# A hybrid S5, attention and MoE block: input parameters first in the queue, the last expert batches in other rooms, one value projection moved

## The chip, the cores and the metric

The kernel runs on one core of a Trainium2 chip. The metric is device time in microseconds, from first to last work on the core. The engines are TensorE (PE), VectorE (DVE), ScalarE (ACT), GpSimd (POOL) and SyncE (SP). SP issues nearly all DMAs, in program order on one queue; ACT issues a few on its own.

## The reference

One layer on 256 tokens of width 1024, all in float32:

```python
hn = rms_norm(h, g_mix)
u, q, k, v = split(hn @ w_in, 4)                   # 512 columns each
y_ssm = s5_mixer(u, ...)                           # 32 groups of 16 channels, 64 complex states, GELU, GLU
q, k = rms_norm per head of 64
y_att = stick_breaking_attention(q, k, v)          # 8 heads, strictly causal
h = h + concat(rms_norm(y_ssm), rms_norm(y_att)) @ w_out
h = h + moe_ffn(rms_norm(h))                       # 64 experts of width 256, top 8 within 4 of 8 groups, one shared expert
```

In the stick-breaking attention A[t,s] = sigmoid(z_ts) times the product over s<j<t of (1 - sigmoid(z_tj)), with z = q.k/8. It is computed with sums of logs: softplus of the scores, and a matmul with a triangle of -1 that adds them up onto the scores in PSUM; one exponential of the sum gives the weights. Each expert is silu(x w1) * (x w3), times the gate, times w2.

## The kernel before

**Front (0 to about 170 us).** SP loads x turned for the u, q, k, v projections, the weights w_in in four parts, and x in two other layouts. ACT issues three small DMAs ahead of its own work (L1150 to L1152): `gains` (the norm gains and the GLU bias), `lam_in` (the S5 parameters) and the skip term. DVE and ACT first work on the S5 parameters (exponentials, range reduction, sines), and both scale x by its gain, tile by tile, into `hnC` (L1147 and L1377). GpSimd copies each scaled tile into another token order (`hnT`, L601). PE projects u from `hnC`, then q and k from `hnT`. DVE goes on with the S5 matrices in `products` (L1465), with `rsqrt_of_mean` of the token sums ahead of the first of them; its result scales what ACT evacuates from PSUM.

PE's program behind the q and k projections is: the S5 kernel K, `project_v(0)` (the values of the first 128 tokens, 8 matmuls), the transposes of the normalised q and k (L730), the scores of head pairs 0 and 1, the first half of `project_v(1)`, and then for each pair m: `add_logs(2m)`, in pair 1 the second half of `project_v(1)`, parts of the S5 output, `add_logs(2m+1)`, the attention values of the pair before, the scores of the pair two on. ACT evacuates the value tiles with `evac_v(0)` and `evac_v(1)`: the first before it evacuates the transposes, the second between the weights of head 1 and the logs of head 4. SP and ACT run their own programs and meet PE by semaphores.

**Experts (170 to 636 us).** The experts go through in batches of four (two, if wide). Eight experts are fixed ahead of the routing, the others are ordered by token count, which the kernel finds out: wide ones, plain ones, small ones, and extra passes for those that overflow 32 slots. In this run there are 18 batches, 0 to 17: the 13 of `FIRST_BATCHES` with rooms written out by hand (`AT13`, `AT2`), plain batches 13, 14 and 15, and small batches 16 and 17. Before batch 16's down projection the shared expert is added in the combine. A small batch has 32 slots for all tokens in one, so four experts take 32 of PE's columns each.

Weights live in rooms: seven of 2 MB for w1 and w3 (`room13`), six of 1 MB for w2 (`room2`). A plain batch in the loop uses the home rooms 5, 0, 1, 2 and 0 to 3. SP waits on `up_done` (2 per batch) and `down_done` (2 per batch) before it loads into a room again. From batch 13 on only the home rooms are in use; rooms 3, 4 and 6 and w2 rooms 4 and 5 are last used in batch 12. For batch 16 `load_batch` runs once more; for batch 17 `load_last` loads every weight in two halves.

On PE a batch is (L1080): up projection of two experts (`up`), `combine` of the batch before (matmuls that scatter its outputs back to tokens), `turn_slots`, up of the other two, `turn` of the activations, `gather_slices` for the next batch, `down`. Small batches inside the hand-written part use `up_all`, which interleaves four experts and stands ahead of the combine. Batch 16 is a small batch whose number isn't known when the program is built, and takes the branch with `up` in two pairs. Batch 17 takes `combine`, then `up_all` in two halves of k.

PE's matmuls and its q, k, v work all carry line L647, the turns L1016, the slot transposes L1043. SP's w13 loads are L332, w2 loads L335, the last batch's L355 and L361.

Of the kernel before, what the change touches and what calls it, by code (L numbers as in the profile page):

```python
# [14 lines left out]
D = 1024  # L15
# [5 lines left out]
L = 8  # L21
# [31 lines left out]
HOME13, HOME2 = (5, 0, 1, 2), (0, 1, 2, 3)  # L53
assert N_LAST == 2 and N_FIRST == len(AT13) == len(AT2) and FIRST_PLAIN <= N_FIRST < N_NORMAL - 1
# [24 lines left out]
def build(nc, I, out):  # L79
    ctx = ExitStack()  # L80
    with ctx:
# [18 lines left out]
        small = sb("small", 512)  # L100
        ps = [ctx.enter_context(nc.psum_tensor(f"bank{i}", [128, 512], FP32)) for i in range(8)]

# [22 lines left out]
        lam_in = par(3 * PR)  # L125
        lam_re, li, ls = (lam_in[:, PR * i:PR * i + PR] for i in range(3))
# [80 lines left out]
        def rooms_of(before, loads, table, home):  # L207
# [29 lines left out]
        gains = sm(2 * KT + 14)  # L237
# [35 lines left out]
        names = """xT_in x_in nat_in params_in d_in gains_in bc_in wu_lo wu_hi wq_in wk_in wv_in wo_in glu_in last13_in last_in sh_in fifth_in wr_in bias_in  # L273
# [30 lines left out]
        def _(sp):  # L304
            sp.dma_start(xT, I["x_turned"].rearrange("p (k t) -> p k t", k=KT)).then_inc(S["xT_in"], 16)
# [41 lines left out]
            def load_last(experts_of, before):  # L347

                for part in range(2):
                    for p in range(NPAIR):  # L350
                        if part == 0:
                            sp.wait_ge(S["up_done"], before * NPAIR + (p + 1))
                        for e in (2 * p, 2 * p + 1):
                            s, w = HOME13[e], slice(2048 * part, 2048 * part + 2048)
                            sp.dma_start(room13[s][:, w], w13v[bass.ds(experts_of[e], 1)].rearrange("o p w -> (o p) w")[:, w]).then_inc(  # L355
                                S["last13_in"] if part == 0 else w13_in[s], 16)
                sp.wait_ge(S["down_done"], before * 2 + 2)
                for hf in range(2):
                    for e in range(EB):
                        s, w = HOME2[e], slice(1024 * hf, 1024 * hf + 1024)  # L360
                        sp.dma_start(room2[s][:, w], w2v[bass.ds(experts_of[e], 1)].rearrange("o p w -> (o p) w")[:, w]).then_inc(  # L361
# [207 lines left out]
            load_batch(listed(SMALL_AT + N_AHEAD * EB), x_before + 1)  # L569
            load_last(listed(EB + (SMALL_AT + N_AHEAD * EB)), x_before + 2)  # L570
# [74 lines left out]
        def _(pe):  # L645
# [75 lines left out]
            pe.wait_ge(S["wv_in"], 16)  # L721
            project_v(0)

# [253 lines left out]
            def up(it, p, before, kind, loads=None):  # L977
# [5 lines left out]
                if isinstance(before, int) and before == 0 and p == 1:  # L983
                    pe.wait_ge(S["fifth_in"], 16)
                for k in range(KT):
                    for i in range(2):
# [3 lines left out]
                        else:  # L990
                            rows, bank = slice(64 * i, 64 * i + 64), ps[p]
                        last = mm(bank[rows, :], xTg[:, k, 32 * e:32 * e + 32] if kind == "small" else xTg[:, k, 64 * e:64 * e + 64],
                                  w13[i][:, k, :], k == 0, k == KT - 1)
                last.then_inc(S["up_done"], 1)

            def up_all(it, before, loads=None, last_batch=False):
# [915 lines left out]
```

## Time and profile before

| | us |
|---|---|
| three timed runs | 637.69, 641.45, 641.45 (median 641.45) |
| profiled execution | 639.36 |
| its span, first to last instruction | 636.4 |
| PE busy | 589.5 (93%) |
| DVE busy | 250.6 (39%) |
| ACT busy | 133.4 (21%) |
| mean DMA rate over the span | 354 GB/s |

The span is what the views of the trace cover, the 2.96 us around it belong to the execution. Busy time of an engine is not its share in what bounds the end: that is read from the waits. Times in the rows are from the span's start.

### The profile page before, as it was taken

What the parts mean: (1) busy time and instruction counts of PE and PEld (TensorE: products, weight loads), DVE (VectorE), ACT (ScalarE), POOL (GpSimd) and SP (SyncE); (2) the same over time, 40 slices, a digit from 0 to 9 for tenths busy, and PEclk for the clock granted to TensorE, in tenths of its full rate; (3) what the DMA queues carried; (4) which work ended last, traced back from release to release, by engine and by line L of the source; (5) the groups of instructions that cost most, each with busy time, mean ns of one, the idle gap of its engine ahead of it and who ended that gap; (6) DMA issues with size and microseconds to landing.
All of it is one profiled execution on the core that took longest, in us unless ns stands there. A gap on an engine that the chain in (4) does not pass through costs nothing.

```text
span 636.4 us, 9908 instructions
## 1 busy us (share of the span) xinstructions
PE 589.5 (93%) x3954; PEld 268.2 (42%) x3954; DVE 250.6 (39%) x674; ACT 133.4 (21%) x288; POOL 17.7 (3%) x48
## 2 busy tenths in 40 slices
PE   2999779999999996899889999999999999999885
PEld 1455446656544433434424434343443434343321
DVE  3999972347751313331322423322231423311211
ACT  3342555204222101102101202020211202020101
POOL 5000011000000000000000000000000000000000
PEclk9999899999999999999998999999999999999989
DMA  8934354995389999999999999899999999999594
GB/s 351 410 131 168 61 120 176 427 400 199 128 286 424 427 422 399 429 430 423 426 423 423 423 429 422 347 421 426 421 429 420 430 420 430 420 427 419 228 392 152
DMA packets 27821, 224.97 MB, mean 354 GB/s; under 512 B 6640, under 2 KB 6640, under 8 KB 9968
## 3 DMA queue, kind: packets, MB, share of 16 engines
q1 hardware_dynamic: 27312, 224.05, 86.2%
q8 instruction: 31, 0.51, 0.3%
q10 hardware_dynamic: 464, 0.30, 0.2%
q14 instruction: 14, 0.11, 0.0%
HBM read 222.11 MB, written 1.05 MB: 351 GB/s over the span
## 4 chain that ended last, share of the span: by engine, by line
PE 74%; DVE 13%; DMA 9%; ACT 2%; issue 1%; SPq 0%; ACTq 0%; POOL 0%; DVEq 0%
PE bank L647 71%; DMA ring<-in_e_w 5%; DVE ring L1374 4%; DVE reg_c L1374 3%; DMA wreg<-in_e_w 2%; PE bank L1016 1%; DMA ring<-in_lam 1%; PE bank L730 1%; DVE wreg L1374 1%; DVE small L1374 1%; SPq L361 0%; DVE reg_d L1377 0%; PE bank L1043 0%; DVE ring L1380 0%; DVE ring L1377 0%
## 5 line engine op out<-in xcount | busy, mean ns | idle before, releaser
L647 PE MATMUL bank<-ring,wreg 128*32 128x512 f32 (+1 forms) x1312 | 256.6, 599 | 3.9 <-DMA ring<-in_e_w 1.5
L647 PE MATMUL bank<-wreg 128*32 128x512 f32 (+4 forms) x393 | 128.6, 585 | 2.9 <-DMA ring<-in_e_w 2.8
L647 PEld LDWEIGHTS bank<-ring,wreg 128*32 128x32 f32 (+1 forms) x1312 | 72.9, 119 | 109.8 <-issue 108.7
L647 PE MATMUL bank<-reg_ab,wreg 128*64 128x512 f32 (+2 forms) x208 | 79.7, 571 | 3.6 <-DMA ring<-in_e_w 2.7
L647 PE MATMUL bank<-wreg,reg_ab 128*128 128x512 f32 (+1 forms) x192 | 76.6, 546 | 0.0
L1374 DVE TENSOR_TENSOR acc<-acc,bank 128x512 f32<-128x512 f32 x68 | 46.8, 688 | 67.0 <-PE bank L647 65.9
L1374 DVE TENSOR_TENSOR wreg<-wreg,bank 128x256 f32<-128x256 f32 x28 | 11.8, 420 | 146.1 <-ACT wreg L1301 146.1
L647 PE MATMUL bank<-reg_d 128*128 128x512 f32 x136 | 63.3, 604 | 1.0 <-DVE reg_d L1811 1.0
L1147 ACT ACTIVATE reg_d<-bank 128x512 f32<-128x512 f32 (+1 forms) x46 | 22.0, 479 | 193.5 <-PE bank L1043 100.6
L647 PEld LDWEIGHTS bank<-wreg 128*32 128x32 f32 (+4 forms) x393 | 35.4, 124 | 41.1 <-issue 40.0
L647 PE MATMUL bank<-side,reg_c 128*128 128x128 bf16 x768 | 50.0, 223 | 0.4 <-ACT wreg L1147 0.3
L647 PE MATMUL bank<-side,wreg 128*32 128x512 f32 (+1 forms) x130 | 49.9, 588 | 0.0
L1811 DVE COPY reg_d<-bank 128x512 f32<-128x512 f32 x27 | 18.7, 692 | 75.7 <-PE bank L647 75.7
L647 PEld LDWEIGHTS bank<-side,reg_c 128*128 128x128 bf16 x768 | 46.3, 100 | 2.9 <-ACT wreg L1147 2.4
L647 PEld LDWEIGHTS bank<-wreg,reg_ab 128*128 128x128 f32 x192 | 33.1, 190 | 32.1 <-issue 31.7
L1301 ACT ACTIVATE wreg<-bank 128x256 f32<-128x256 f32 x28 | 10.7, 383 | 160.3 <-PE bank L647 160.3
L647 PE MATMUL bank<-wreg,reg_d 128*128 128x512 f32 (+1 forms) x96 | 33.7, 507 | 11.3 <-DVE reg_d L1377 11.3
L1377 DVE TENSOR_SCALAR wreg<-bank,small 128x256 f32<-128x256 f32 (+1 forms) x68 | 26.6, 433 | 38.5 <-PE bank L647 38.5
L647 PEld LDWEIGHTS bank<-reg_ab,wreg 128*64 128x64 f32 (+2 forms) x208 | 25.8, 138 | 37.5 <-issue 36.7
L647 PEld LDWEIGHTS bank<-reg_d 128*128 128x128 f32 x136 | 24.5, 189 | 39.0 <-issue 39.0
L1147 ACT ACTIVATE wreg<-bank,small 128x256 f32<-128x256 f32 (+1 forms) x68 | 26.0, 433 | 16.1 <-PE bank L647 16.1
L647 PEld LDWEIGHTS bank<-wreg,reg_d 128*128 128x128 f32 x96 | 16.2, 198 | 26.3 <-issue 14.5
(187 smaller groups left out, 378.8 us busy)
## 6 DMA issues: line engine op xcount, KB each, us to landing
ring<-in_e_w SPq DMA_DIRECT2D x37, 2048.0 KB, 16.8
ring<-in_e_w SPq DMA_DIRECT2D x50, 1024.0 KB, 14.1
wreg<-in_e_w SPq DMA_DIRECT2D x14, 2048.0 KB, 18.4
reg_ab<-in_e_w SPq DMA_DIRECT2D x8, 2048.0 KB, 14.4
side<-in_e_w SPq DMA_DIRECT2D x8, 1024.0 KB, 16.4
wreg<-in_e_w SPq DMA_DIRECT2D x8, 1024.0 KB, 15.0
wreg<-in_w_in SPq DMA_DIRECT2D x3, 2048.0 KB, 23.3
wreg<-in_w_out SPq DMA_DIRECT2D x1, 4096.0 KB, 13.9
```

Of the source, the lines that this page charges most:

```text
L647: return nc.tensor.matmul(out_, lhsT, rhs, start=start, stop=stop, **kw)
L730: last = nc.tensor.transpose(ps[2 + n][:, 256 * m + 128 * a:256 * m + 128 * a + 128], qk[:, a, c0:c0 + 128], ident[:, :])
L1016: last = nc.tensor.transpose(ps[p][:, 128 * j:128 * j + 128], av[:, j, :], ident[:, :])
L1147: return nc.scalar.activation(out_, in_, ACT.Copy, scale=scale)
L1301: nc.scalar.activation(silu_o[p], ps[p][:, 0:256], ACT.Silu).then_inc(S["silu_done"], by)
L1374: return nc.vector.tensor_tensor(out_, a, b, op)
L1377: return nc.vector.tensor_scalar(out_, a, s1, s2, op0, op1)
L1811: nc.vector.tensor_copy(y_s[:, a, 512:1024], ps[y_bank(a) + 1][:, :]).then_inc(S["y_dve"], by)
```

## The change

Five edits.

1. `gains` and `lam_in` become one tensor `first_in` of 78 columns, loaded by one DMA that SP issues first of all. The two DMAs on ACT's queue and the semaphore `gains_in` go.
2. In `products` for `Et` the inverse square root of the token sums (`token_scales`) runs after the first three products, not ahead of them.
3. `project_v(0)` stands behind the scores of pairs 0 and 1, and the halves of `project_v(1)` in pairs 0 and 1 of the loop, between the two `add_logs`. ACT's `evac_v(0)` stands behind the logs of heads 0 to 3.
4. Expert 7, second of batch 1's second pair, is loaded into room 0 in two halves; the first is issued once half of batch 0's first up projection is done (`up_part`).
5. The last two batches have rooms of their own, `END13` and `END2`: batch 16 rooms 3, 6, 4, 5 (w2: 4, 5, 0, 1), batch 17 rooms 0, 1, 2, 3 (w2: 2, 3, 4, 5). `load_end` issues all their loads. Both use `up_all`, batch 16 ahead of the combine. Of batch 17 only room 3 and w2 rooms 4 and 5 are loaded in halves.

```diff
+END13, END2 = ((3, 6, 4, 5), (0, 1, 2, 3)), ((4, 5, 0, 1), (2, 3, 4, 5))
...
+            sp.dma_start(first_in[:, :], I["first"]).then_inc(S["params_in"], 16)
             sp.dma_start(xT, I["x_turned"].rearrange("p (k t) -> p k t", k=KT)).then_inc(S["xT_in"], 16)
...
+            def load_end(one, two, plain):
+
+                end = plain + 1
+                sp.wait_ge(S["up_done"], N_FIRST * NPAIR)
+                load13(3, one[0])
+                load13(6, one[1])
+                load13(4, one[2])
+                sp.wait_ge(S["down_done"], N_FIRST * 2)
+                load2(4, one[0])
+                load2(5, one[1])
+                sp.wait_ge(S["up_done"], plain * NPAIR + 1)
+                load13(5, one[3])
+                load13(0, two[0])
+                sp.wait_ge(S["up_done"], plain * NPAIR + 2)
+                load13(1, two[1])
+                load13(2, two[2])
+                sp.wait_ge(S["down_done"], plain * 2 + 2)
+                load2(0, one[2])
+                load2(1, one[3])
+                load2(2, two[0])
+                load2(3, two[1])
+                sp.wait_ge(S["up_done"], end * NPAIR + 2)
+                w13 = w13v[bass.ds(two[3], 1)].rearrange("o p w -> (o p) w")
+                sp.dma_start(room13[3][:, 0:2048], w13[:, 0:2048]).then_inc(S["last13_in"], 16)
+                sp.dma_start(room13[3][:, 2048:4096], w13[:, 2048:4096]).then_inc(w13_in[3], 16)
+                sp.wait_ge(S["down_done"], end * 2 + 2)
...
-            pe.wait_ge(S["wv_in"], 16)
-            project_v(0)
...
             scores_of_pair(1)
-            project_v(1, range(0, 4))
+            pe.wait_ge(S["wv_in"], 16)
+            project_v(0)
...
                 add_logs(2 * m)
-                if m == 1:
-                    project_v(1, range(4, KT))
+                if m < 2:
+                    project_v(1, range(4 * m, 4 * m + 4))
...
+            sp.wait_ge(S["up_part"], 1)
+            sp.dma_start(room13[0][:, 0:2048], w13v[EB + 3, :, 0:2048]).then_inc(S["part_in"], 16)
             sp.wait_ge(S["up_done"], 1)
-            load13(0, EB + 3)
+            sp.dma_start(room13[0][:, 2048:4096], w13v[EB + 3, :, 2048:4096]).then_inc(w13_in[0], 16)
...
-                elif kind == "small" and isinstance(before, int):
-                    up_all(it, before, loads)
+                elif kind == "small":
+                    up_all(it, before, loads, end)
...
-            batch(x_before + 1, "small", then="small", shared=True, loads=x_loads + 1)
-            batch(x_before + N_LAST, "small", "small", None, loads=x_loads + N_LAST)
+            batch(x_before + 1, "small", then="small", shared=True, loads=x_loads + 1, end=0)
+            batch(x_before + 2, "small", "small", None, loads=x_loads + 1, end=1)
```

How the instructions stand before, on PE around the first sum of logs (bank 7 is the second value tile, bank 6 the first; `reg_d,ring` are the sums of logs, `reg_c` alone the scores):

```order
L647 MATMUL bank4<-reg_c 128x128
L647 MATMUL bank5<-reg_c 128x128
L647 MATMUL bank7<-wreg,reg_ab 128x512 x4
L647 MATMUL bank2<-reg_d,ring 128x256
L647 MATMUL bank2<-reg_d,ring 128x128 x2
L647 MATMUL bank3<-reg_d,ring 128x256
L647 MATMUL bank3<-reg_d,ring 128x128 x2
```

And now, in the same place:

```order
L671 MATMUL bank4<-reg_c 128x128
L671 MATMUL bank5<-reg_c 128x128
L671 MATMUL bank6<-wreg,reg_ab 128x512 x8
L671 MATMUL bank2<-reg_d,ring 128x256
L671 MATMUL bank2<-reg_d,ring 128x128 x2
L671 MATMUL bank7<-wreg,reg_ab 128x512 x4
L671 MATMUL bank3<-reg_d,ring 128x256
L671 MATMUL bank3<-reg_d,ring 128x128 x2
```

Eight matmuls of the first value tile stand where four of the second did, and these four stand between the sums of heads 0 and 1.

On SP, the loads of batch 16 before, behind the loop over the plain batches (`reg_ab` is room 5, `ring` rooms 0 to 3; ISA rows are waits and address registers):

```order
L332 ISA [waits up_done]
L332 DMA reg_ab<-in_e_w13 128x4096
L332 ISA
L332 DMA ring<-in_e_w13 128x4096
L340 REGISTER_ALU
L332 ISA [waits up_done]
L332 DMA ring<-in_e_w13 128x4096
L332 ISA
L332 DMA ring<-in_e_w13 128x4096
L335 ISA [waits down_done]
L335 DMA ring<-in_e_w2 128x2048
```

And now (`wreg` 128x4096 is room 6, then room 4; `side` and `wreg` 128x2048 are w2 rooms 4 and 5):

```order
L340 DMA ring<-in_e_w13 128x4096
L340 ISA
L340 DMA wreg<-in_e_w13 128x4096
L340 ISA
L340 DMA wreg<-in_e_w13 128x4096
L343 ISA
L343 DMA side<-in_e_w2 128x2048
L343 ISA
L343 DMA wreg<-in_e_w2 128x2048
L365 ISA
L340 ISA
L340 DMA reg_ab<-in_e_w13 128x4096
```

Three w13 loads and two w2 loads now stand ahead of the one into room 5, which is the fourth that batch 16's up projection reads.

## Rows read from the trace of the kernel before

**Rows 1.** The page's slices: GB/s in each of 40 slices of 15.9 us

```profile
GB/s 351 410 131 168 61 120 176 427 400 199 128 286 424 427 422 399 429 430 423 426 423 423 423 429 422 347 421 426 421 429 420 430 420 430 420 427 419 228 392 152
```

**Rows 2.** Timeline of all engines, first 16 us: start, duration, engine, instruction, count

```profile
0.81 0.41 SPq L305 DMA_DIRECT2D ring<-in_x_turned  x1
...
9.93 1.69 ACT L1147 ACTIVATE reg_d<-ring,small 128x256 f32<-128x256 f32 x4
...
10.91 1.91 DVE L1377 TENSOR_SCALAR reg_d<-ring,small 128x256 f32<-128x256 f32 x4
...
11.33 4.49 POOL L601 COPY reg_ab<-reg_d 128x256 f32<-128x256 f32 x8 [5.71 <-DVE reg_d L1377]
...
13.72 2.13 DVE L1377 TENSOR_SCALAR ring<-ring 128x16 f32<-128x16 f32 x1
```

**Rows 3.** DMA issues: queue, count, size, us to landing (x_turned; issued 1.27; parameters)

```profile
ring<-in_x_turned SPq DMA_DIRECT2D x1, 1024.0 KB, 5.3
...
wreg<-in_w_in SPq DMA_DIRECT2D x1, 1024.0 KB, 7.5
...
ring<-in_lam ACTq DMA_DIRECT2D x1, 24.0 KB, 7.7
```

**Rows 4.** Timeline of PE and ACT, 60 to 98 us; in brackets idle before, its releaser

```profile
63.30 7.13 PE L647 MATMUL bank<-wreg,reg_ab 128*128 128x512 f32 x16
72.93 3.58 PE L730 MATMUL bank<-ident,reg_ab 128*128 128x128 f32 x16 [2.49 <-DVE reg_ab L1374]
...
78.79 3.70 PE L647 MATMUL bank<-wreg,reg_ab 128*128 128x512 f32 x8
82.33 1.92 PE L647 MATMUL bank<-reg_d,ring 128*128 128x256 f32 x12
...
86.47 1.14 PE L647 MATMUL bank<-reg_d,ring 128*128 128x256 f32 x6 [0.43 <-POOL reg_d L607]
...
91.09 0.69 ACT L1147 ACTIVATE reg_c<-bank,small 128x512 f32<-128x512 f32 x1 [6.02 <-PE bank L647]
```

**Rows 5.** Windows: us, PE, PEld, DVE, ACT, POOL busy, granted clock, DMA share, GB/s

```profile
73.00:74.00 1.00, 1.00 (x5) 1.00 (x6) 1.00 (x2) 0.66 (x1) 0.00 (x0) 0.50 0.00 0
...
252.00:254.00 2.00, 2.00 (x24) 0.78 (x20) 0.00 (x0) 0.00 (x0) 0.00 (x0) 1.00 0.99 414
...
616.00:618.00 2.00, 2.00 (x16) 0.76 (x12) 0.00 (x0) 0.00 (x0) 0.00 (x0) 0.50 0.95 311
```

**Rows 6.** Timeline of PE, 235 to 325 us: three waits

```profile
241.91 0.50 PE L1016 MATMUL bank<-ident,wreg 128*128 128x128 f32 x2 [2.30 <-DVE wreg L1374]
...
251.69 0.59 PE L647 MATMUL bank<-wreg 128*32 128x512 f32 x1 [2.80 <-DMA ring<-in_e_w]
...
321.91 0.63 PE L647 MATMUL bank<-ring,wreg 128*32 128x512 f32 x3 [1.46 <-DMA wreg<-in_e_w]
```

**Rows 7.** DMA issues at 249.09, 544.85 and 571.88, one each: us to landing

```profile
ring<-in_e_w SPq DMA_DIRECT2D x1, 1024.0 KB, 5.0
...
ring<-in_e_w SPq DMA_DIRECT2D x1, 1024.0 KB, 12.2
...
ring<-in_e_w SPq DMA_DIRECT2D x1, 1024.0 KB, 11.1
```

**Rows 8.** Timeline of PE, 570 to 627 us: batches 16 and 17

```profile
570.99 0.59 PE L647 MATMUL bank<-reg_ab,wreg 128*32 128x512 f32 x1
...
588.67 7.06 PE L647 MATMUL bank<-ring,wreg 128*32 128x512 f32 x32
596.80 0.51 PE L1016 MATMUL bank<-ident,wreg 128*128 128x128 f32 x2 [1.07 <-DVE wreg L1374]
...
600.14 3.64 PE L647 MATMUL bank<-ring,wreg 128*32 128x512 f32 x32
...
614.92 0.59 PE L647 MATMUL bank<-reg_ab,wreg 128*32 128x512 f32 x1 [2.70 <-DMA ring<-in_e_w]
...
625.84 1.92 PE L647 MATMUL bank<-ring,wreg 128*32 128x512 f32 x16 [1.50 <-DMA ring<-in_e_w]
```

More of the change, by code:

```diff
@@ L99, in build @@
         ident = sb("ident", 128)
-        small = sb("small", 512)
+        small = sb("small", 480)
         ps = [ctx.enter_context(nc.psum_tensor(f"bank{i}", [128, 512], FP32)) for i in range(8)]
+        GAINS = 2 * KT + 14
+        first_in = sb("first_in", GAINS + 3 * PR)
+        gains = first_in[:, 0:GAINS]
         taken = {}
@@ L205, in weights2, with rooms_of @@
             return slot2[s], w2_in[s], li * 16 + 16
-        def rooms_of(before, loads, table, home):
+        def rooms_of(before, loads, table, home, end=None):
+            if end is not None:
+                again = set(sum(table is AT13 and END13[:end] or table is AT2 and END2[:end] or (), ()))
+                return [loads + (times(table, s) + LOADS_BEHIND - N_FIRST + 1) if s in home else times(table, s) + (s in again)
+                        for s in (END13 if table is AT13 else END2)[end]], (END13 if table is AT13 else END2)[end]
             it = 0 if before is None else before + 1
@@ L358, in load_last @@
                 for hf in range(2):
-                    for e in range(EB):
-                        s, w = HOME2[e], slice(1024 * hf, 1024 * hf + 1024)
-                        sp.dma_start(room2[s][:, w], w2v[bass.ds(experts_of[e], 1)].rearrange("o p w -> (o p) w")[:, w]).then_inc(
+                    for s, e in ((4, two[2]), (5, two[3])):
+                        w = slice(1024 * hf, 1024 * hf + 1024)
+                        sp.dma_start(room2[s][:, w], w2v[bass.ds(e, 1)].rearrange("o p w -> (o p) w")[:, w]).then_inc(
@@ L993, in up, with up_all @@
                                   w13[i][:, k, :], k == 0, k == KT - 1)
+                    if before is None and p == 0 and k == KT // 2 - 1:
+                        last.then_inc(S["up_part"], 1)
                 last.then_inc(S["up_done"], 1)
[L996 to L998 removed]
+            def up_all(it, before, loads=None, end=None):
+                li, slots = rooms_of(before, loads, AT13, HOME13, end)
                 w13, arrived, count = zip(*(weights13(li[e], slots[e]) for e in range(EB)))
[L1000 to L1001 removed]
+                for e in range(EB):
+                    if end != 1 or slots[e] != 3:
+                        pe.wait_ge(arrived[e], count[e])
+                    else:
+                        pe.wait_ge(S["last13_in"], 16)
                 for k in range(KT):
[L1003 to L1005 removed]
+                    if k == KT // 2 and end == 1:
+                        pe.wait_ge(arrived[3], count[3])
                     for e in range(EB):
@@ L1017, in turn, with down @@
                 last.then_inc(S["t_done"], by)
-            def down(it, a, before, kind, loads=None):
-                li, slots = rooms_of(before, loads, AT2, HOME2)
+            def down(it, a, before, kind, loads=None, end=None):
+                li, slots = rooms_of(before, loads, AT2, HOME2, end)
                 w2, arrived, landed = zip(*(weights2(li[i], slots[i]) for i in range(EB)))
@@ L1078, in down_and_combine_last, with batch @@
                         mm(ps[y_bank(a) + hf][:, :], PT[:, a, :], y_s[:, 0, 512 * hf:512 * hf + 512]).then_inc(S["comb_mm"], 1)
-            def batch(before, kind="plain", was="plain", then="plain", shared=False, loads=None):
+            def batch(before, kind="plain", was="plain", then="plain", shared=False, loads=None, end=None):
                 it = 0 if before is None else before + 1
@@ L1126, in batch @@
                         pe.wait_ge(S["acc_added"], before * 4 + (2 * a + 2))
-                    down(it, a, before, kind, loads)
+                    down(it, a, before, kind, loads, end)
             count_extras()
@@ L1240, in _ @@
             exp_log(3)
+            evac_v(0)
             for h in range(NH):
```

63 lines of the change are left out of this document (21 added, 42 removed).

## The prediction

> **What bounds the kernel now.** Four views were read, in this order: the page's slices, the timeline of the first 100 us, the DMA issues with their times to landing, and the timeline of the last 80 us. The slices [rows 1] show a DMA queue that moves 420 to 430 GB/s in nearly every slice from 191 us to 588 us. TensorE (PE) is as full there, so weights and matmuls are neck and neck; who waits for whom changes by stage. The first 100 us are a chain of small work. The transfer of the S5 parameters, small as it is, lands 7.7 us after its issue [rows 3], and VectorE (DVE) scales its first x tile only at 10.91, behind the work on them; PE, like GpSimd, starts on that tile at 11.3 [rows 2]. From 13.72 DVE works almost without a break until q and k are normalised, and PE sits idle for 2.49 us before 72.93 waiting for that [rows 4]. In the middle two waits for weights stand out, 2.80 and 1.46 us [rows 6], and at the end PE waits 1.07 us before 596.80, 2.70 before 614.92 and 1.50 before 625.84 [rows 8].
>
> **Part 1, parameters in front.** The profiled execution took 639.36 us, its span 636.4 with 2.96 around it. All shifts below are against it.
> x_turned is issued at 0.81 [rows 2] and lands 5.3 us later, at 6.1; the first half of the u weights is issued behind it, at 1.27, and lands 7.5 us later, at 8.8 [rows 3]. The new transfer goes ahead of both in SP's queue and costs them one issue slot, 0.41 us for such a DMA (six later input transfers too): 6.5 and 9.2. It is small and first in its queue, so I take it to be there before x_turned. Then DVE starts on x at 6.5 and not at 10.91, 4.4 us earlier. GpSimd's eight copies (4.49 us) start 0.4 us behind it and end at 11.4 instead of 15.82. That end is what counts: the 16-column DVE operation issued at 13.72 takes 2.13 us and ends with the last copy [rows 2]. So the DVE chain moves by 4.4 us. If it hung on ScalarE's (ACT) two sines instead, it would move by 3.4, from ACT's x copies at 9.93 to 6.5 [rows 2].
> This is where the Trainium skill bears (SBUF — State Buffer, "Who interferes with whom"): a DVE instruction in a mode that uses both ports is fully blocked while a GpSimd instruction holds the shared pair. The 2.13 us agree with it. By that page the shift is 4.4, without it 3.4.
> PE starts when the u weights are there, 9.2, 2.1 us earlier. The inverse square root of the token sums moves three DVE products later; both orders have the same DVE work, and its readers (u evacuations, needed before the transposes some 10 us on) keep cover. If that cover went it would cost the 2.4 us of those small operations.
>
> **Part 2, the first value projection moved.** In the old place it takes 7.13 us from 63.30 [rows 4]. With part 1 that would be 61.2 to 68.3, and q and k are normalised at 72.93-4.4 = 68.5: in its old place it hides in an idle PE and costs nothing. Moved, PE idles about 7.3 us before 68.5, then transposes and scores end at 78.79-4.4 = 74.4, and now the whole projection (16 records at 0.43 us, 6.9 us) stands ahead of the first sum of logs. Before, that sum followed the half projection at 82.33 with no wait [rows 4], so its inputs are ready 4.4 us earlier and it really queues behind the projection. From the scores' end to the end of the last value projection there were 91.05-78.79 = 12.26 us. Now: 12.26 + 6.9, less 0.43 for the GpSimd wait that is covered, less about 0.3 because one exponential and not two stands before the third pair's scores = 18.4. It ends at 74.4+18.4 = 92.8, 1.8 us later than before. ACT stands behind it: it waited 6.02 us for the same event at 91.09 and has the logs of heads 4 to 7 queued behind that evacuation [rows 4]. So attention and all that follows move by **+1.8** (+2.8 with the 3.4 shift).
> The clock in the transposes is already at half (1.2 of 2.4 GHz) after the 2.49 us of idle [rows 5]; a longer idle changes nothing there.
>
> **Part 3, expert 7 in two halves.** The first MB is issued when half of the first up matmuls are done, 3.5 us before 180.74, in a queue that moves only 286 GB/s in that slice [rows 1]. A MB takes 2.45 us at 428 GB/s; the stream gains 2.1 of it (0.35 I take as lost beside the neighbour in the queue). The first DMA wait, 2.80 us before 251.69 [rows 6], falls to about 0.7. But the stream then has nothing to move: its next issue, at 249.09, waits for a down projection that hasn't moved, and lands 5.0 us later whatever came before, which is about what a MB takes on an empty queue [rows 7]. Of the gain the stream keeps 0.25 us, my estimate from that row. PE now runs 2.1 us ahead into the next wait, the one for room 6 before 321.91 [rows 6], and waits 1.46+2.1-0.25 = 3.3 there. Net -0.25. But will the clock fall in a wait of 3.3 us? It fell after 2.49 and after 2.70, and not after 2.80: 252 to 254 ran at full clock [rows 5]. A fallen spell is dear: the 16 transposes from 72.93 ran 3.58 us at half clock [rows 4, 5], so 1.8 of it is the clock's. I take the fall as likelier, 1.8-0.25: **+1.5**. Bounds: -2.1 if the gain stays, +1.5.
> Here the Trainium skill speaks against the change (TensorE: Matmul & The Clock Gate, "HAM oscillation — how this bites in real kernels"): a DMA wait long enough makes the following matmuls run cold. By that page one long wait is dearer than two short ones, +1.5; without it this part is -0.25. The trace agrees in two of three gaps.
>
> **Part 4, the end.** Batch 16 no longer uses rooms 5, 0, 1, 2 in two pairs but 3, 6, 4, 5 at once. The loads are issued in the order 3, 6, 4, then both w2, then 5. That issue may come earlier, but the queue is full: batch 15's last load, issued at 544.85, lands at 557.1; 10 MB further on, the load issued at 571.88 lands at 583.0 [rows 7]. Room 5 of the new order is exactly the tenth MB (3x2 + 2x1 + 2). All four rooms are now waited for at the first matmul, which stood at 570.99 and needed only two [rows 8]. PE waits 583.0-571.0 = 12.0 us, and then runs at half clock for such a spell: +1.8.
> Against that: four experts of 32 columns run beside each other (32 records in 3.64 us, where two beside each other take 7.06), so both ups take 7.2 instead of 14.1: -6.9. The 1.07 wait before batch 16's turn becomes the 2.30 that a batch of this form shows before 241.91 [rows 6], since silu and product now follow the sums of the batch before: +1.2. Batch 17's waits go, since its rooms are issued a batch earlier: -2.7, -1.5, and -1.8 for the half clock behind the first [rows 5]. Sum +12.0+1.8-6.9+1.2-6.0 = **+2.1**. If the queue keeps 430 GB/s without a pause, 10 MB (a MB here is 1,048,576 bytes) take 24.4 us, the wait is 10.5 and the sum +0.6.
>
> **Sum.** 1.8+1.5+2.1 = +5.4: 644.8 us against the profiled 639.36. The median of the runs shown, 641.45, lies 2.1 above that execution and the lowest run 1.7 below it; I stay with the sum. Own range: 639.7 (1.8-2.1+0.6) to 645.9 (2.8+1.5+2.1).
>
> **Rivals.**
> *The end loads come in time.* Then the 12.0 and the 1.8 behind it are not paid, and the end is 2.1-13.8 = -11.7: 639.36+1.8+1.5-11.7 = 631 us. For it: the three free rooms have been idle since batch 12. Against it: the queue is in order and full, and SP reaches these loads only after the loop [rows 1, 7].
> *The small transfer doesn't lead.* The moved projection costs 6.9-0.7 = 6.2 whatever happens; the shift of the DVE chain pays for it. The parameters landed 7.7 us after issue before [rows 3]. If the new one does so it is there at 8.5, not at 8.96, DVE moves by 0.4 and the front costs +5.8: 639.36+5.8+1.5+2.1 = 649 us, slower by over 1%. It decides as soon as the shift is under 3.4 us with the rest as forecast. For it: the traffic of x and weights behind it on the same engines. Against: it is issued first.
> *Nothing in the middle.* The clock holds in the 3.3 us wait and the queue doesn't pause: 1.8-0.25+0.6 = +2.2, 641.5 us.
>
> **How the numbers follow.** Forecast 0.50, nothing in the middle 0.15, small transfer late 0.23, loads in time 0.12. One per cent, 6.4 us, is about what a measurement of this kernel can tell from no change. Slower by over 1% gets the late transfer and a little of the forecast's upper end, 0.26; faster by over 1% the loads in time, 0.12; the rest 0.62. The range takes the late transfer in and leaves most of the fast case out: 636 to 650.
>
> **What would show it.** Part 1: DVE's first x tile near 6.5, GpSimd's copies ending near 11.4. Part 2: an idle of about 7 us before the q and k transposes near 68.5, ACT's evacuation of the second value tile near 92.8. Part 3: a wait under 1 us near 253 and one of about 3.3 near 323, with the clock at half behind it. Part 4: a wait of 10 to 12 us for a w13 load before batch 16, the ups in about 7 to 9 us, no DMA wait in batch 17. A wait under 6 us there, or none before the transposes, makes the prediction wrong.

## The result and the profile after

| | before | changed |
|---|---|---|
| median of 7 runs, us | 640.12 | 646.36 |
| lowest, highest | 637.69, 641.45 | 644.06, 647.04 |
| ratio, 95% interval | | 1.0086 (1.0064 to 1.0109) |
| profiled execution, its span | 639.36, 636.4 | 646.36, 644.4 |

The changed kernel is slower by 0.9%. Between the two profiled executions the span grew by 8.0 us. First the slices of the changed kernel, each now 16.1 us (PE's granted clock, then GB/s); they answer to [rows 1]:

```profile
PEclk9999699999999999899998999999999999996999
...
GB/s 349 403 212 116 58 31 188 403 424 204 106 323 424 428 420 367 429 432 421 425 425 428 419 430 412 353 425 411 422 432 418 429 426 427 419 424 429 420 190 65
```

The clock has two dips to 6 tenths, in slice 5 and in the fourth slice from the end. The queue no longer has a gap in its last ten slices, except at the very end, yet that bought no time. The timeline of all engines, start of the program, answers to [rows 2]:

```profile
0.80 0.40 SPq L312 DMA_DIRECT2D first_in<-in_first  x1
1.25 0.42 SPq L313 DMA_DIRECT2D ring<-in_x_turned  x1
...
1.47 3.51 POOL L616 MEMSET ring<- 128x4096 f32 x1
...
2.82 2.32 DVE L1400 TENSOR_SCALAR ring<-first_in 128x16 f32<-128x16 f32 x1 [1.75 <-DMA first_in<-in_first]
...
6.80 1.90 DVE L1400 TENSOR_SCALAR reg_d<-ring,first_in 128x256 f32<-128x256 f32 x4
7.22 4.51 POOL L625 COPY reg_ab<-reg_d 128x256 f32<-128x256 f32 x8 [1.58 <-DVE reg_d L1400]
...
9.76 1.99 DVE L1400 TENSOR_SCALAR ring<-ring 128x16 f32<-128x16 f32 x1
```

The parameters are there at 2.8, two microseconds after their issue and not 7.7 [rows 3]. DVE's first x tile starts at 6.80, 4.11 earlier than before, and GpSimd's copies end at 11.73, 4.09 earlier. Next PE from 58 to 99 us, with ACT's evacuation of the second value tile; this answers to [rows 4]:

```profile
58.74 2.00 PE L671 MATMUL bank<-ring 64*16 64x128 f32 x128
68.87 3.67 PE L751 MATMUL bank<-ident,reg_ab 128*128 128x128 f32 x16 [8.12 <-DVE reg_ab L1397]
73.32 2.93 PE L671 MATMUL bank<-reg_c 64*128 64x256 f32 x16 [0.78 <-ACT reg_c L1173]
76.18 7.54 PE L671 MATMUL bank<-wreg,reg_ab 128*128 128x512 f32 x16
83.56 1.04 PE L671 MATMUL bank<-reg_d,ring 128*128 128x256 f32 x6
84.43 3.60 PE L671 MATMUL bank<-wreg,reg_ab 128*128 128x512 f32 x8
...
91.32 3.60 PE L671 MATMUL bank<-wreg,reg_ab 128*128 128x512 f32 x8
...
98.57 0.92 PE L671 MATMUL bank<-reg_c 64*128 64x256 f32 x8 [1.98 <-ACT reg_ab L1248]
...
94.96 0.69 ACT L1173 ACTIVATE reg_c<-bank,small 128x512 f32<-128x512 f32 x1 [5.52 <-PE bank L671]
```

PE is idle for 8.12 us ahead of the transposes, which start 4.06 earlier than before. The whole projection of the first tile stands from 76.18, and the second tile's ends at 94.92 (91.32 and 3.60). The scores took 1.58 us before (the row at 77.28) and take 2.93 now: windows show why (us, PE, PEld, DVE, ACT, POOL busy, granted clock, DMA share, GB/s).

```profile
69.00:70.00 1.00, 1.00 (x6) 1.00 (x7) 1.00 (x2) 0.00 (x0) 0.00 (x0) 0.50 0.00 0
73.00:74.00 1.00, 0.68 (x4) 0.59 (x6) 0.94 (x4) 0.98 (x2) 0.00 (x0) 0.50 0.29 39
...
586.00:588.00 2.00, 1.09 (x8) 0.46 (x12) 0.00 (x0) 0.00 (x0) 0.00 (x0) 0.50 0.98 418
...
609.00:612.00 3.00, 2.27 (x19) 2.21 (x20) 0.67 (x3) 0.64 (x2) 0.00 (x0) 0.59 1.00 418
...
269.00:271.00 2.00, 2.00 (x22) 2.00 (x20) 0.52 (x2) 0.84 (x2) 0.00 (x0) 0.50 0.92 389
```

The granted clock is 0.50 in the transposes (69 to 70) and in the scores (73 to 74), so the scores now run at 1.2 GHz too; before, only the transposes did. Stretches behind 586, 609 and 269 us also run at half clock, the second of them only in part (0.59). The middle and the end of PE's timeline, which answer to [rows 6] and [rows 8]:

```profile
245.79 0.51 PE L1043 MATMUL bank<-ident,wreg 128*128 128x128 f32 x2 [2.30 <-DVE wreg L1397]
254.35 0.59 PE L671 MATMUL bank<-wreg 128*32 128x512 f32 x1 [1.58 <-DMA ring<-in_e_w]
...
325.84 0.63 PE L671 MATMUL bank<-ring,wreg 128*32 128x512 f32 x3 [1.57 <-DMA wreg<-in_e_w]
...
586.91 1.03 PE L671 MATMUL bank<-ring,wreg 128*32 128x512 f32 x1 [11.78 <-DMA reg_ab<-in_e_w]
...
609.73 0.70 PE L1043 MATMUL bank<-ident,wreg 128*128 128x128 f32 x2 [2.31 <-DVE wreg L1397]
610.22 4.32 PE L671 MATMUL bank<-side,reg_c 128*128 128x128 bf16 x48
...
622.90 7.07 PE L671 MATMUL bank<-ring,wreg 128*32 128x512 f32 x64
...
632.15 0.62 PE L671 MATMUL bank<-ring,wreg 128*32 128x512 f32 x2 [0.58 <-ACT wreg L1173]
```

Batch 16 waits 11.78 us for room 5. The DMA issue of that load says how it stood in the queue (answering to [rows 7]; issued at 556.39; last figure: us to landing):

```profile
reg_ab<-in_e_w SPq DMA_DIRECT2D x1, 2048.0 KB, 30.4
```

It lands at 586.8. Batch 17 has no wait for a DMA left.

### The profile page after: what moved, and what is told of

It reads as the page before. It is cut to its first block, busy times and chain, and to the rows that moved or that the text cites. A ratio compares the mean times of both kernels' runs of the same rounds, so it can differ in the third digit from the quotient of the medians.

```text
span 644.4 us, 9890 instructions
## 1 busy us (share of the span) xinstructions
PE 587.7 (91%) x3954; PEld 271.2 (42%) x3954; DVE 252.1 (39%) x674; ACT 133.4 (21%) x288; POOL 17.7 (3%) x48
## 4 chain that ended last, share of the span: by engine, by line
PE 73%; DVE 12%; DMA 10%; issue 2%; ACT 1%; SPq 1%; DVEq 0%; ACTq 0%
PE bank L671 70%; DMA reg_ab<-in_e_w 5%; DVE ring L1397 4%; DVE reg_c L1397 3%; DMA ring<-in_e_w 2%; DMA wreg<-in_e_w 2%; PE bank L1043 1%; DMA ring<-in_x_turned 1%; DVE wreg L1397 1%; PE bank L751 1%; SPq L389 1%; DVE small L1397 1%; PE bank L1070 0%; DVE ring L1403 0%; DVE side L1397 0%
## 5 line engine op out<-in xcount | busy, mean ns | idle before, releaser
L671 PE MATMUL bank<-ring,wreg 128*32 128x512 f32 (+1 forms) x1264 | 250.3, 597 | 14.3 <-DMA reg_ab<-in_e_w 11.8
L671 PE MATMUL bank<-wreg 128*32 128x512 f32 (+4 forms) x441 | 145.5, 600 | 1.7 <-DMA ring<-in_e_w 1.6
L671 PEld LDWEIGHTS bank<-ring,wreg 128*32 128x32 f32 (+1 forms) x1264 | 71.4, 119 | 124.9 <-issue 123.9
L671 PE MATMUL bank<-reg_ab,wreg 128*64 128x512 f32 (+2 forms) x192 | 73.5, 575 | 0.9 <-DVE reg_ab L1637 0.9
L671 PE MATMUL bank<-side,wreg 128*32 128x512 f32 (+1 forms) x146 | 57.1, 588 | 0.0
L671 PEld LDWEIGHTS bank<-wreg 128*32 128x32 f32 (+4 forms) x441 | 39.2, 124 | 39.8 <-issue 38.7
L671 PE MATMUL bank<-side,reg_c 128*128 128x128 bf16 x768 | 52.8, 230 | 0.1
L671 PEld LDWEIGHTS bank<-side,reg_c 128*128 128x128 bf16 x768 | 49.3, 104 | 2.4 <-ACT wreg L1173 1.7
L1836 DVE COPY reg_d<-bank 128x512 f32<-128x512 f32 x27 | 18.7, 691 | 75.7 <-PE bank L671 75.7
L1400 DVE TENSOR_SCALAR wreg<-bank,first_in 128x256 f32<-128x256 f32 (+1 forms) x68 | 26.6, 433 | 41.1 <-PE bank L671 41.1
L1173 ACT ACTIVATE wreg<-bank,first_in 128x256 f32<-128x256 f32 (+1 forms) x68 | 25.9, 432 | 17.9 <-PE bank L671 17.9
## 6 DMA issues: line engine op xcount, KB each, us to landing
ring<-in_e_w SPq DMA_DIRECT2D x48, 1024.0 KB, 18.7
```

Of the source, the lines that this page charges most:

```text
L671: return nc.tensor.matmul(out_, lhsT, rhs, start=start, stop=stop, **kw)
L1173: return nc.scalar.activation(out_, in_, ACT.Copy, scale=scale)
L1400: return nc.vector.tensor_scalar(out_, a, s1, s2, op0, op1)
L1836: nc.vector.tensor_copy(y_s[:, a, 512:1024], ps[y_bank(a) + 1][:, :]).then_inc(S["y_dve"], by)
```

## The experiments

Two marks cut each profile into three stretches that can be compared between runs: PE's scores of pair 3, which follow a wait of 1.97 or 1.98 us for ACT (94.70 before), and the last of the middle's 2.30 us waits for DVE (335.13 before). A = up to the first, B = between, C = from the second to the span's end.

| run | edits | A | B | C | median us | ratio to before (95%) |
|---|---|---|---|---|---|---|
| before | none | 94.70 | 240.4 | 301.3 | | |
| changed | 1 to 5 | 98.57 | 240.5 | 305.3 | 646.36 | 1.0086 (1.0064 to 1.0109) |
| changed, again | 1 to 5 | 98.91 | 242.5 | 302.6 | 645.9 | 1.0096 (1.0063 to 1.0129) |
| front_params | 1, 2 | 90.51 | 242.6 | 299.8 | 636.57 | 0.995 (0.9922 to 0.9978) |
| value_moved | 3 | 103.11 | 245.1 | 300.9 | 651.26 | 1.0145 (1.009 to 1.0199) |
| half_load | 4 | 94.72 | 240.2 | 300.9 | 639.79 | 1.0015 (0.9987 to 1.0044) |
| end_rooms | 5 | 94.70 | 243.3 | 304.0 | 642.88 | 1.0051 (1.0026 to 1.0075) |
| value_back | 1, 2, 4, 5 | 90.61 | 244.2 | 304.1 | 637.91 | 0.9955 (0.9931 to 0.9979) |
| value_twice | 1 to 5, filled idle | 95.58 | 242.8 | 303.7 | 643.26 | 1.0054 (1.0028 to 1.008) |
| end_pairs | 5, pairs | 94.74 | 242.8 | 297.9 | 637.29 | 0.9953 (0.9924 to 0.9983) |
| best | 1, 2, 5, pairs, order | 90.57 | 241.8 | 293.9 | 630.18 | 0.9846 (0.9806 to 0.9886) |
| best, again | the same | 90.10 | 245.5 | 295.0 | 630.36 | 0.9843 (0.98 to 0.9887) |
| best_half | the same and 4 | 89.90 | 244.3 | 293.8 | 629.97 | 0.9825 (0.9784 to 0.9867) |
| late_memset | 1, 2, clearing moved | 94.06 | 241.2 | 300.9 | 637.98 (one execution) | |

A to C are from one profiled execution each, the medians and ratios from all timed runs. "Pairs" and "order" are explained at end_pairs and best. A repeats within 0.8 us wherever the front is the same, C within 2.8 wherever the end is. B goes from 240.2 to 245.5 with no relation to any edit. So the front can be read from one profile. The end takes several, though its groups don't overlap: 299.8 to 301.3 with the old end, 302.6 to 305.3 with the changed one. The middle can't be read from one profile.

**Parameters in front (front_params).** The kernel before with

```diff
+sp.dma_start(first_in[:, :], I["first"]).then_inc(S["params_in"], 16)
...
-act.dma_start(gains, I["gains"]).then_inc(S["gains_in"], 16)
-act.dma_start(lam_in, I["lam"]).then_inc(S["params_in"], 16)
...
+products(EtV, ..., L, False, token_scales)
```

Expected: 

> The kernel before with edits 1 and 2 alone (one parameter transfer in front, the token scales three products later). Theory: the parameter transfer is what held the chain up to the q and k transposes, the chain moves by the 4.1 us that the changed kernel showed, nothing later takes it back. The value projection in its old place then fills PE until about 68.3, PE waits under 1 us before the transposes at 68.8, the clock does not fall there, and they run 2.1 us instead of 3.6: 4.1 to 5.6 us less than before, 634 to 636 us. Rival: what the front gives, the weight stream takes back in the expert stage, because its first loads do not move: within 1 us of before, 639.

Measured: -0.5%. PE's timeline:

```profile
62.08 7.13 PE L650 MATMUL bank<-wreg,reg_ab 128*128 128x512 f32 x16
69.05 1.91 PE L733 MATMUL bank<-ident,reg_ab 128*128 128x128 f32 x16
72.37 1.58 PE L650 MATMUL bank<-reg_c 64*128 64x256 f32 x16 [1.40 <-ACT reg_c L1150]
...
90.51 0.92 PE L650 MATMUL bank<-reg_c 64*128 64x256 f32 x8 [1.98 <-ACT reg_ab L1226]
```

The value projection runs straight into the transposes, which take 1.91 us at full clock (granted clock 1.00 from 69 to 71) where they took 3.58. ACT, now late with q and k, takes part of that back (1.40 against 0.78). A is 4.2 us shorter. In this profile the first wait for weights in the experts, 4.35 us, is 1.6 longer than before; over the timed runs 0.5% is left, 3.2 us, so not all of the front's gain arrives at the end. Edits 1 and 2 were run only together; the earlier x tile (rows above) belongs to edit 1, what edit 2 gives or costs by itself is not shown.

**Value projection moved (value_moved).** The kernel before with

```diff
-project_v(0)                        # ahead of the q and k transposes
...
-project_v(1, range(0, 4))
+project_v(0)                        # behind scores_of_pair(1)
...
-if m == 1:
-    project_v(1, range(4, KT))
+if m < 2:
+    project_v(1, range(4 * m, 4 * m + 4))
```

and ACT's evacuation moved with it. Expected: 

> The kernel before with edit 3 alone (value projections behind the scores). Theory: the projection leaves an idle PE and stands in the chain: 6.2 us by the prediction's sum. The idle before the transposes grows from 2.49 to about 9.6 us, and the clock stays at half through transposes and scores, which costs 1.4 more: +7.6 us, 647. Rival 1: the length of the idle changes nothing in the clock: +6.2, 645.6. Rival 2: the order among the pairs of heads wins back part, because ACT has logs to work on meanwhile: +3 to +4, 643.

Measured: +1.45%, four runs. PE's timeline:

```profile
72.92 3.67 PE L727 MATMUL bank<-ident,reg_ab 128*128 128x128 f32 x16 [8.34 <-DVE reg_ab L1372]
77.37 2.93 PE L647 MATMUL bank<-reg_c 64*128 64x256 f32 x16 [0.78 <-ACT reg_c L1145]
```

A grows by 8.4 us. That is more than 6.2, and the scores at 2.93 us (1.58 before) show most of the rest: the half clock outlasts the transposes. The median is 11.6 above that of before, and the ratio's interval, 5.8 to 12.7 us, is wide. B is 4.7 longer in this profile, whose 3.70 us wait before 261 was followed by half clock; how much of that follows from the edit is open.

**The idle filled (value_twice, after_again).** The changed kernel with the first value tile computed once more, unread, in its old place:

```diff
+pe.wait_ge(S["wv_in"], 16)
+for k in range(KT):
+    mm(ps[6][:, :], hnT[:, k, 0:128], w_in[:, 3, k, :], k == 0, k == KT - 1)
 pe.wait_ge(S["qk_normed"], 2)
```

Expected: 

> The changed kernel with the eight matmuls of the first value tile done twice: once more where they stood before (their result is not read), and again behind the scores. Nothing is taken off PE; only the 8.12 us idle before the q and k transposes is filled. Theory: the long idle costs clock as well as room: with PE busy until about 68 the transposes run 2.1 us and not 3.67, the scores 1.6 and not 2.93, and the scores end 2.7 us earlier, at 73.5; PE then has its second projection to do, 92.2 for ScalarE's evacuation of the second value tile: 2 to 3 us less than the changed kernel. Rival: transposes and scores are slow in the changed kernel for another reason (their inputs come one by one from VectorE and ScalarE): no change, scores end at 76.2.

For the comparison: 

> The changed kernel once more, for the comparison with the run that does the first value tile twice. Both theories: 0.9% above the kernel before, as measured.

Measured: 643.26 against 645.9 us. PE's timeline:

```profile
61.94 7.13 PE L671 MATMUL bank<-wreg,reg_ab 128*128 128x512 f32 x16
68.91 1.91 PE L755 MATMUL bank<-ident,reg_ab 128*128 128x128 f32 x16
72.08 1.58 PE L671 MATMUL bank<-reg_c 64*128 64x256 f32 x16 [1.26 <-ACT reg_c L1177]
73.59 7.13 PE L671 MATMUL bank<-wreg,reg_ab 128*128 128x512 f32 x16
...
95.58 0.92 PE L671 MATMUL bank<-reg_c 64*128 64x256 f32 x8 [1.98 <-ACT reg_ab L1252]
```

And the window of the scores, with a granted clock of 1.00:

```profile
72.00:74.00 2.00, 1.92 (x17) 1.59 (x18) 1.94 (x5) 1.31 (x2) 0.00 (x0) 1.00 0.18 22
```

Seven microseconds of work whose result nobody reads make the kernel 2.6 us faster by the medians. The two ratios' intervals overlap a little (up to 1.008, from 1.0063); the firmer figure is A, 3.0 to 3.3 shorter, where A repeats within 0.8. The inputs of the transposes and the scores come from DVE and ACT as before, so the rival in the expectation is out. The run separates the two prices of edit 3. With PE kept busy the projection itself costs 95.58-90.6 = 5.0 us, less than the 6.2 of the sum; front_params has waits of 1.00 and 0.42 us behind the scores, into which part of the projection can fall. The clock that the idle loses costs 3.0 to 3.3.

**Value projection back (value_back).** The changed kernel without edit 3. Expected: 

> The changed kernel with edit 3 undone: both value projections where they were, edits 1, 2, 4 and 5 kept. Theory: the moved projection is the whole loss of the front. The changed kernel has its scores of pair 3 at 98.57, the run with the parameters alone in front has them at 90.51: 8.1 us less than the changed kernel up to the experts, of which the weight stream takes about 1 us back as it did in that run (4.2 us gained in front, 3.5 left in the end): 638 to 640 us. Rival: the losses don't add, and the stream takes back most of it because the end waits for loads: 642 or more.

Measured: 637.91, -0.45%; A is 90.61. Moving the projection back takes the changed kernel from 0.9% above before to 0.5% below. The end's loss is still in it: C is 304.1.

**Expert 7 in halves (half_load, best_half).** The kernel before, later the best version, with

```diff
+sp.wait_ge(S["up_part"], 1)
+sp.dma_start(room13[0][:, 0:2048], w13v[EB + 3, :, 0:2048]).then_inc(S["part_in"], 16)
 sp.wait_ge(S["up_done"], 1)
-load13(0, EB + 3)
+sp.dma_start(room13[0][:, 2048:4096], w13v[EB + 3, :, 2048:4096]).then_inc(w13_in[0], 16)
```

and on PE the signal `up_part` and a wait for `part_in`. Expected: 

> The kernel before with edit 4 alone (expert 7 in two halves). Theory: the wait before 251.7 shrinks by about 1.2 us, and the wait before 321.9 grows by the same, since the stream had nothing to move in between: within 0.5 us of before. Rival 1, the forecast: the longer second wait drops the clock, +1.5. Rival 2: the stream keeps the gain, -1.2 to -2.1. The wait before 321.9 tells them apart: 2.7 in the theory, 1.5 in rival 2.

Expected on the best version: 

> The best version so far with edit 4 added (expert 7 in two halves). Theory: the next wait for weights takes what the first gives, and what is left drowns in the stream's own spread: within 0.3% of the best version without it. Rival: with less waiting elsewhere the 1.2 to 2.1 us of the first wait are kept: 0.2 to 0.3% faster than it, with the stretch from pair 3's scores to the last wait of the middle clearly under 240 us. Rival 2: the first wait's gain makes the second long enough to drop the clock: 1.5 us slower.

Measured: 1.0015 (0.9987 to 1.0044), and 629.97 us beside 630.36 of the same kernel without it. The two waits of half_load:

```profile
250.75 0.59 PE L649 MATMUL bank<-wreg 128*32 128x512 f32 x1 [1.89 <-DMA ring<-in_e_w]
...
321.74 0.63 PE L649 MATMUL bank<-ring,wreg 128*32 128x512 f32 x3 [1.07 <-DMA wreg<-in_e_w]
```

The first wait shrank by 0.9, but the second, where the theory had 2.7, did not grow. One profile doesn't settle it, since each wait varies by microseconds from execution to execution. All fourteen profiles together say more (PE's two waits for weights, us; 0 where the timeline shows none):

| | first wait (before 251.69 in rows 6) | second wait (before 321.91) | mean of each |
|---|---|---|---|
| with the edit: changed, again, half_load, value_back, value_twice, best_half | 1.58, 4.14, 1.89, 0, 2.59, 0.23 | 1.57, 0, 1.07, 2.60, 2.01, 2.63 | 1.7 and 1.6 |
| without: before, front_params, value_moved, end_rooms, end_pairs, best, best_again, late_memset | 2.80, 4.35, 3.70, 2.00, 1.93, 2.01, 3.17, 3.62 | 1.46, 0, 0, 0, 0, 0.84, 0, 0 | 2.9 and 0.3 |

On average the first wait is 1.2 us shorter with the edit and the second 1.4 longer, as the theory has it: the next wait takes what the first gives. The clock fell behind one of the two waits in three of the six profiles with the edit (in value_back and best_half behind the second one, 2.60 and 2.63) and in four of the eight without, each time behind the first. B is 242.4 us on average with the edit and 242.8 without, inside a spread of 5.3. These runs show no effect of the edit on the time; that the wait moves is a mean over profiles that differ in other edits too, and not shown beyond that.

**Rooms at the end (end_rooms).** The kernel before with END13, END2, load_end and up_all for batch 16. Expected: 

> The kernel before with edit 5 alone (rooms of their own for the last two batches). Theory: batch 16 waits 11.8 us for room 5's load, the clock is at half behind it (2.5 us) and behind the wait for silu and product (1.4), batch 17 gives 6.3 back: +4.0 us, 643.4. Rival, the forecast's sum: the second clock fall does not come with it, and the end costs +2.1. Rival 2: the end costs nothing by itself and the loss comes from the front's shift against the stream: within 1 us of before.

Measured: +0.5%. PE's timeline at the end:

```profile
586.13 1.03 PE L666 MATMUL bank<-ring,wreg 128*32 128x512 f32 x1 [12.10 <-DMA reg_ab<-in_e_w]
608.68 0.51 PE L1037 MATMUL bank<-ident,wreg 128*128 128x128 f32 x2 [2.30 <-DVE wreg L1394]
```

The wait is the edit's own, whatever the front does. C averages 303.9 us in the five profiles with this end (305.3, 302.6, 304.0, 304.1, 303.7) and 300.8 in the five with the old one: +3.2. The second clock fall, behind the 2.3 us wait for DVE that precedes batch 16's turn, is there in the changed kernel (the 48 matmuls behind it take 4.32 us) and in value_back, but not here, where the matmul at 608.68 took 0.51, nor in value_twice, nor in the changed kernel's second profile (3.06 us for the 48 in all three).

**Batch 16 in pairs (end_pairs).** end_rooms with

```diff
-elif kind == "small":
-    up_all(it, before, loads, end)
+elif kind == "small" and isinstance(before, int):
+    up_all(it, before, loads)
```

so that batch 16 goes to the branch with two pairs around the combine, where `up` now takes its rooms from END13. Expected: 

> The kernel before with edit 5, but batch 16's up projections in two pairs around the combine, as before; the loads are issued in the changed kernel's order. Theory: room 5's load lands near 583, 5 us ahead of the second pair, so the 12 us wait goes, at the price of the 7 us that four beside each other save. What is late next is w2 in room 1, behind seven w13 loads in the queue: near 602.6 against a down projection at 600.1, a wait of 2.5. Batch 17 keeps its gain of 6.0: -3.5 us against before, 636, or -1.7 if the clock falls in the 2.5. Rival: the end is bound by the stream as such, and whatever order is used it ends as before, 639 to 640.

Measured: -0.5%. PE's timeline:

```profile
605.47 0.59 PE L666 MATMUL bank<-side,wreg 128*32 128x512 f32 x1 [2.89 <-DMA ring<-in_e_w]
```

The 12 us wait is gone, and what is late next is w2, by 2.89 us, as expected from the queue's order. C is 297.9, 6.0 below the changed end and 2.9 below the old one: the saving of 6.9 us by four experts side by side was bought with a wait of 12 that two pairs don't have.

**The order of the last loads (best).** The kernel before with edits 1 and 2 and end_pairs' end, and in `load_end`

```diff
 load13(1, two[1])
+sp.wait_ge(S["down_done"], plain * 2 + 2)
+load2(0, one[2])
+load2(1, one[3])
 load13(2, two[2])
-sp.wait_ge(S["down_done"], plain * 2 + 2)
-load2(0, one[2])
-load2(1, one[3])
+sp.wait_ge(S["up_done"], end * NPAIR + 1)
...
 load2(2, two[0])
 load2(3, two[1])
-sp.wait_ge(S["up_done"], end * NPAIR + 2)
```

with the loads of room 3's two halves behind the new wait, where `...` stands, and no longer behind the old one. Expected: 

> The kernel before with edits 1, 2 and 5; batch 16 in two pairs; SP issues w2 of rooms 0 and 1 ahead of w13 of room 2, and reloads room 3 behind the first pair of batch 16 and not behind both. Theory: front 3.5 us less, end 6.0 less (no DMA wait in batches 16 and 17, no clock fall between them): 630 us. Rival: stream-bound end, where earlier matmuls only wait longer: 634 to 636.

And again: 

> The best version so far once more, so that its gain has a narrower interval and the run with edit 4 stands beside it. Theory: 1.5% below the kernel before, as in its four runs; the stretch behind the last wait of the middle takes 294 us again, against 300 to 301 of the versions with the old end. Rival: the first four runs were lucky in the middle stretch, and it is 1.1%.

Measured: 630.18 and 630.36 us, 1.5 to 1.6% below before, faster than both kernels. All waits of PE over 0.5 us behind 580 in the first profile:

```profile
592.92 0.51 PE L1040 MATMUL bank<-ident,wreg 128*128 128x128 f32 x2 [1.07 <-DVE wreg L1394]
601.03 3.67 PE L669 MATMUL bank<-reg_d 128*128 128x512 f32 x8 [1.13 <-DVE reg_d L1833]
613.01 0.50 PE L1040 MATMUL bank<-ident,wreg 128*128 128x128 f32 x2 [1.09 <-DVE wreg L1394]
614.10 0.62 PE L669 MATMUL bank<-ring,wreg 128*32 128x512 f32 x2 [0.58 <-ACT wreg L1170]
```

None is for a DMA. C is 294.2 on average of three, 6.5 below the old end; with A 4.1 to 4.8 below that of before, front and end together give about 11 us in the profiles, of which the timed runs show 10.

**GpSimd's clearing moved (late_memset).** front_params with

```diff
-nc.gpsimd.memset(Tm, 0.0).then_inc(S["T_zero"], 1)
 ...
 nc.gpsimd.tensor_copy(chunked(hnT[:, k, :]), ...)
+nc.gpsimd.memset(Tm, 0.0).then_inc(S["T_zero"], 1)
```

Expected: 

> The kernel before with edits 1 and 2, and GpSimd's clearing of the 128x4096 buffer (3.51 us from 1.47 in the changed kernel) moved behind its eight x copies. Theory: the two engines lock each other out of a shared port. VectorE's first 128x16 operation, 2.32 us in the changed kernel and ending with that clearing, takes under 0.3 us, its first x tile starts at x_turned's landing near 6.2 instead of 6.8, and one of its 128x16 operations behind the copies stretches by up to 3.5 us instead. Rival: the first operation is slow because it is the first, or because its input has just landed: 2.3 us again, and no stretched one behind the copies.

Measured in one profiled execution (637.98 us), timeline of all engines, then PE's:

```profile
2.88 0.17 DVE L1377 TENSOR_SCALAR ring<-first_in 128x16 f32<-128x16 f32 x1 [1.80 <-DMA first_in<-in_first]
...
6.43 1.91 DVE L1377 TENSOR_SCALAR reg_d<-ring,first_in 128x256 f32<-128x256 f32 x4 [1.51 <-DMA ring<-in_x_turned]
...
10.22 4.53 DVE L1377 TENSOR_SCALAR ring<-ring 128x16 f32<-128x16 f32 x1
...
11.15 3.57 POOL L605 MEMSET ring<- 128x4096 f32 x1
...
71.85 2.98 PE L733 MATMUL bank<-ident,reg_ab 128*128 128x128 f32 x16 [2.71 <-DVE reg_ab L1374]
75.61 2.93 PE L650 MATMUL bank<-reg_c 64*128 64x256 f32 x16 [0.78 <-ACT reg_c L1150]
```

The operation that took 2.32 us takes 0.17, and another of the same size takes 4.53 and ends 0.03 us behind the moved clearing. The lockout is shown: the wait goes wherever GpSimd's work goes. It costs nearly all that the front had gained, too. PE is idle for 2.71 us again before the transposes, transposes and scores lose the full clock (2.98 and 2.93 us where front_params has 1.91 and 1.58), and A is 94.06 against 90.51. Left where it was, at the very start, the clearing is cheaper.

## Why the prediction was right, and where its parts were not

The time, 646.36 against 644.8 forecast, the range 636 to 650 and the side of the change came out; the narrower own range ended at 645.9 (645.8 by its terms), 0.5 below. The parts did less well: 1.8+1.5+2.1 = +5.4 was forecast, and the span of the profiled execution grew by 3.9+0.1+4.0 = 8.0. By stretches, over all profiles with the same front or end, the changes are +4.0 (A), nothing measurable (B) and +3.2 (C), 7.2; the timed ratio says 5.5 (4.1 to 7.0). That 5.5 stands so near to 5.4 is in part luck: the 1.5 of part 3 that these runs don't show made up for most of what was missing in the front (2.2) and at the end (1.1).

*Part 1 held.* The small transfer leads, sooner than I assumed (2.8), so the rival that it doesn't is dead. DVE's chain moved by 4.1 and not 4.4: GpSimd's clearing of a buffer ends at 4.98 and now lies over DVE's first operation, which takes 2.32 us, and the x tile starts at 6.80 and not when x_turned lands. That the chain hangs on the end of GpSimd's work and not on the sines is shown by late_memset. There GpSimd ended 2.99 us later than in the changed kernel (14.72 against 11.73), ACT's second sine only 0.24 later (9.56 against 9.32), and the transposes started 2.98 later (71.85 against 68.87). The page cited for it (the Trainium skill, SBUF — State Buffer, "Who interferes with whom") is borne out by late_memset, and would have told of the new collision too, had I looked at which GpSimd work the earlier chain would slide under.

*Part 2: the projection's place stayed right, the clock wrong.* From the scores' end to the end of the last value projection 94.92-76.18 = 18.7 us were measured, 18.4 forecast. What failed is the step "a longer idle changes nothing there". With 8.12 us of idle the half clock covered the scores too (2.93 for 1.58 us) and touched the projection's first matmuls (7.54 for 7.13). The evacuation came at 94.96 instead of 92.8: 0.3 from the chain, about 1.4 from transposes and scores (68.87 to 76.18 is 7.31 us, 5.86 before) and 0.3 from the projection. The step also missed the other side: with the projection in its old place, part 1 would have closed the idle and freed the transposes from the half clock, which front_params showed. That is why the move costs 8.1 to 8.4 us in A and not 6.2.

*Part 3: the handing over was right in kind, the clock term not shown.* The forecast +1.5 was made of a second wait growing to 3.3 and a clock fall behind it. In the changed kernel's profile that wait was 1.57 and the clock held behind it. It did fall, but behind the 2.30 us wait for DVE before 267.57; the 1.2 us gained at 254 were gone by 317. Over fourteen profiles the first wait gives 1.2 us and not 2.1, the second takes about as much, and the fall forecast behind it came in two profiles of six, while without the edit the first wait had such falls in four of eight. So the step that failed is to count the fall as a cost of the edit alone. The rival "nothing in the middle" fits better.

*Part 4: the mechanism was right, the sum short by 1.9.* The wait was 11.78 (12.0 forecast), the later silu wait 2.31 (2.30), batch 17 gave 6.3 back (6.0). The clock was the mis-sized term: ups of 9.72 us (from 586.91) instead of 7.2 are +2.5 where 1.8 stood, and the turn matmuls behind the 2.31 us wait ran for the most part at half clock, 4.74 us to the down projection instead of 3.34, +1.4 where nothing stood. This second fall is in two of the five profiles with this end; over the five the sum is short by 1.1. "The end loads come in time" is refuted: room 5 landed at 586.8 against 575.1 wanted.

Three clock terms out of four (nothing in part 2, +1.8 in part 3, +1.8 and -1.8 in part 4) were too low or in the wrong place. The page cited in part 3 (the Trainium skill, TensorE: Matmul & The Clock Gate, "HAM oscillation — how this bites in real kernels") says that matmuls behind a long enough wait run cold; value_twice agrees with it, 3.0 to 3.3 us at the place where I had written zero.

## What to carry to other kernels

Work that hid in an idle engine was free here, and it also kept the clock of what came next: before such work is moved out, price both, and ask whether another edit is about to close the same idle. In a queue that is full and in order, a room that is free early is worth only as much as the load's place in the queue: count the megabytes ahead of the one that is waited for last, and let the matmuls that need it come last (two pairs) before making them faster side by side. Before a chain is moved forward, look at what the other engines do there: it may slide under work that it was clear of. Where a stretch varies by 5 us from execution to execution, one profile can't judge an edit worth 1.

## What the runs showed of the hardware that was not expected

The same program had its first wait for weights at 1.58 us in one profiled execution and 4.14 in another; the load waited for was issued at 239.83 and 240.16 and landed at 254.2 and 257.1. The clock behind a wait is as changeable: behind the two waits for weights of the middle it fell after 2.60, 2.63, 3.17, 3.70, 4.14 and 4.35 us and held after 2.59, 2.80 and 3.62 (late_memset); after 2.0 us it fell in end_rooms and held in best. So the length of a wait alone doesn't say whether the clock falls behind it. And PE busy with unread work was faster than PE idle, by 3.0 to 3.3 us at the end of the front. One DVE operation on 128x16 elements took 0.17, 2.32 or 4.53 us, as GpSimd was at work or not. And the two-kilobyte transfer of the skip term, on ACT's queue in both kernels, landed 7.6 us after its issue at 1.75 before and 1.9 us after its issue at 0.80 now: the queue was the same, what stood ahead of it and beside it was not.
